# Three input tiles transposed in a row at the front of a streaming encoder step, the fourth between the first passes

## The chip, the cores and the metric

The kernel runs on one core of one Trainium2 chip. The metric is the device time of one execution in microseconds (us), as the median of several runs. One further execution is taken by the hardware profiler; every row below is from that one, with times counted from its first instruction. Engines: PE (TensorE), DVE (VectorE), ACT (ScalarE), POOL (GpSimd), SP (SyncE, which here only issues DMAs). PSUM, the accumulators' memory, has eight banks, 0 to 7.

## The reference, cut to what matters

The reference is one layer of a hybrid encoder: retention and differential attention in parallel, a convolutional feed-forward part and a gated embedding, for 1024 prompt frames and 32 sample frames of width 1024. The change lies in its first two lines:

```python
h = rms_norm(x, lp['g_mix'])     # x * rsqrt(mean(x*x) + EPS) * g_mix
z = h @ lp['w_in']
rq, rk, rv, rg, dq, dk, dv, ga, gb = jnp.split(z, SPLIT_IDX, axis=-1)
...
o_r = rms_norm(o_r).astype(x.dtype).reshape(B, T, RET_V) * jax.nn.silu(rg)
```

All is float32. The first products that the kernel makes are those for the gate `rg`.

## The kernel before, in words

**Precision.** Every product is made of three passes on numbers split into a high part (`w_hi`, `a_hi`, rounded to the fast float32 format) and a rest (`w_lo`, `a_lo`): high by high, high by low, low by high (`three`, L637 to L641). POOL splits weights (`split`, L530 to L539: one TENSOR_SCALAR for the high part, one TENSOR_TENSOR for the rest); ACT rounds the activations (L1242), and DVE takes the rest (`x_lo_part`, L1752).

**Tiles.** The 1056 frames are 9 tiles of 128 rows (the last has 32). SP loads them and the first weights in the order x0, x1, w0, x2, x3, w1, x4 to x8, w2, w3 (L455 to L464). Of each tile PE makes 8 transposes into a pair of PSUM banks (`x_transposes`, L674), chosen by `x_bank`: even tiles banks 6 and 7, odd tiles 4 and 5. DVE multiplies the pair by the gain `g_mix` into `a_pre` (`pre`, L1747), ACT rounds it into `a_hi` (L1242, semaphore `hi_done`), then copies the unscaled pair into `full` (L1244, semaphore `x_ev`), which frees the banks; DVE writes `a_lo` (L1755, `lo_done`). A tile's transposes wait until the tile two before it is copied. The last part of the scaling, the division by the root of the mean square, is applied after the products.

**Products.** A product column block `n` has three accumulators of 352 frames, banks 0, 1, 2 for even `n` and 3, 4, 5 for odd `n` (`acc`). A third `c` of the frames needs tiles up to 3(c+1) - 1, so it waits for `lo_done` to reach 3(c+1) (`first_gate`, L694). PE's order is written out by hand (L705 to L733): tiles 0 to 3, 16 passes of block 0 (`first_passes`, L685), tile 4, its remaining 8 passes, tile 5, then four half blocks of 12 matmuls with tiles 6, 7 and 8 between them, and then whole blocks. Block 1's thirds 1 and 2 use banks 4 and 5 and wait until all odd tiles are copied (`x_ev` at 8). A half block is 4 of the 8 slices of the depth (`half`).

**Behind the front.** When all tiles are copied ACT squares the 9 input tiles for the norm (L1249, `xs_done`). POOL's splits 4 and on wait for the last of these (L545), and so does DVE before it evacuates block 0 (`raw_gate`, L1770), which PE's third block awaits (`acc_free`, L730). DVE then builds nine small diagonal matrices (L1785), which nine PE products read after that block (L735 to L739). POOL's split 1 waits for `lo_done` 3, split 2 and 3 for 9 (L543).

```python
            pre(0)
            pre(1)
            x_lo_part(0)
            pre(2)
            x_lo_part(1)
            x_lo_part(2)
            for i in range(3, TILES):
                pre(i)
                if i > 3:
                    x_lo_part(i - 1)
            x_lo_part(LAST)
```

Of the kernel before, what the change touches and what calls it, by code (L numbers as in the profile page):

```python
# [22 lines left out]
P = 128  # L23
# [79 lines left out]
def rows(i):  # L103

    return P if i < LAST else NS


def kernel_program(nc, t):
    with ExitStack() as ctx:
# [89 lines left out]

        def x_bank(i):  # L200

            return 6 if i % 2 == 0 else 4

        def x_block(i):

            return ps[:, x_bank(i):x_bank(i) + 2, :].rearrange("p b (k c) -> p (b k) c", k=4)[:, :, 0:rows(i)]
# [114 lines left out]
        S = {n: sem(n) for n in names.split()}  # L321
# [314 lines left out]
        def _(pe):  # L636
# [37 lines left out]
            def x_transposes(i):  # L674

                r, src = rows(i), x_tile(i)
                pe.wait_ge(x_landed[i], 16)
                if i >= 2:
                    pe.wait_ge(S["x_ev"], i - 1)
                for k in range(KT):  # L680
                    last = pe.transpose(ps[:, x_bank(i) + k // 4, (k % 4) * P:(k % 4) * P + r],
                                        src[:, k * P:(k + 1) * P], ident[0:r, 0:r])
                last.then_inc(S["x_tr"], 1)
# [10 lines left out]
            def first_gate(n, c, k0=0, k1=KT):  # L694

                if c == 0 and k0 == 0:
                    pe.wait_ge(S["w_split"], n + 1)
                pe.wait_ge(S["lo_done"], 3 * (c + 1))
                if n == 1 and c:
                    pe.wait_ge(S["x_ev"], LAST)  # L700
                for k in range(k0, k1):
                    last = bank_piece(n, n, k, c)
                return last
# [2 lines left out]
            x_transposes(0)  # L706
            pe.wait_ge(S["const_in"], 16 * 4)
            pe.transpose(ps[:, 0, 0:26], vecs[0:26, 0, :], ident[0:26, 0:26]).then_inc(S["vec_tr"], 1)
            for i in range(1, 4):
                x_transposes(i)  # L710
            pe.wait_ge(S["gain_ev"], 1)
            half = KT // 2
            pe.wait_ge(S["w_split"], 1)
            pe.wait_ge(S["hi_done"], 3)
            first_passes(0, ((w_hi, a_hi), (w_lo, a_hi)))
            x_transposes(4)
            pe.wait_ge(S["lo_done"], 3)
            first_passes(0, ((w_hi, a_lo),), stop=True)
            x_transposes(5)
            for i, n, c, k0 in ((6, 1, 0, 0), (7, 1, 0, half), (8, 0, 1, 0)):  # L720
                first_gate(n, c, k0, k0 + half)
                x_transposes(i)
            first_gate(0, 1, half)
            first_gate(1, 1)
            first_gate(0, 2).then_inc(S["acc_done"], 1)
            first_gate(1, 2).then_inc(S["acc_done"], 1)
# [8 lines left out]
            for i in range(TILES):  # L735
                r = rows(i)
# [40 lines left out]
            j = FIRST - 1  # L777
# [5 lines left out]
            for s in range(RET_TILES + 4):  # L783
                n = s
                if n < RET_TILES:
                    h, i = divmod(n, TILES)
# [11 lines left out]
                c = s - RET_TILES  # L798
# [6 lines left out]
                n = s - 1  # L805
                if 0 <= n < RET_TILES:
                    r = rows(n % TILES)
# [7 lines left out]
                n = s - 2  # L815
                if 0 <= n < RET_TILES:
                    r = rows(n % TILES)
# [5 lines left out]
                n = s - 3  # L823
                if 0 <= n < RET_TILES:
                    h, i = divmod(n, TILES)
                    r = rows(i)
# [17 lines left out]
                n = s - 4  # L844
                if 0 <= n < RET_TILES:
                    r = rows(n % TILES)
# [110 lines left out]
            for s in range(DIFF_STEPS):  # L957
                now, turned, scored, weighed, normed = (tile_at(s, lag) for lag in range(5))
                fill = fill_at(s, 0)
                if now:  # L960
                    h, i, n = now
# [17 lines left out]
                if scored:  # L979
                    h, i, n = scored  # L980
# [8 lines left out]
                if weighed:  # L989
                    h, i, n = weighed  # L990
# [5 lines left out]
                if now:  # L996
                    h, i, n = now
# [12 lines left out]
                if weighed:  # L1010
                    h, i, n = weighed
# [12 lines left out]
                if scored:  # L1024
                    h, i, n = scored
# [5 lines left out]
                if now:  # L1031
                    h, i, n = now
# [12 lines left out]
                if turned:  # L1045
                    h, i, n = turned
                    r = rows(i)
# [7 lines left out]
                if weighed and every > 4:  # L1055
                    h, i, n = weighed
                    pe.wait_ge(S["at1_ev"], h * 4 + (i - 3))
                    weigh_v(i, 4, every).then_inc(S["pv_done"], 1)
                if normed:
                    h, i, n = normed  # L1060
                    r = rows(i)
# [171 lines left out]
        def _(act):  # L1233
# [4 lines left out]
            full_k = full[:, :].rearrange("p (k n) -> p k n", k=KT)  # L1238
            for i in range(TILES):
                r = rows(i)  # L1240
                act.wait_ge(S["pre_done"], i + 1)
                act.activation(a_hi_k[:, :, i * P:i * P + r], a_pre_k[:, :, i * P:i * P + r],  # L1242
                               ACT.Copy).then_inc(S["hi_done"], 1)
                act.copy(full_k[:, :, i * P:i * P + r], x_block(i)).then_inc(S["x_ev"], 1)  # L1244
            act.wait_ge(S["x_ev"], TILES)
            act.dma_start(xt_d.rearrange("k p n -> p k n"), full_k).then_inc(S["xt_st"], 16)
            act.wait_ge(S["lam_m"], 1)
# [33 lines left out]
            for j, k0 in enumerate(pair_k0):  # L1281
                n = pair_at[j][1]
# [455 lines left out]
        def _(dve):  # L1738
# [8 lines left out]
            def pre(i):  # L1747
                dve.wait_ge(S["x_tr"], i + 1)
                dve.tensor_tensor(a_pre_k[:, :, i * P:i * P + rows(i)], x_block(i),
                                  cols[:, 0:KT].unsqueeze(2).broadcast_to([P, KT, rows(i)]), ALU.mult).then_inc(S["pre_done"], 1)  # L1750

            def x_lo_part(i):  # L1752
                at = slice(i * P, i * P + rows(i))
                dve.wait_ge(S["hi_done"], i + 1)
                dve.tensor_tensor(a_lo_k[:, :, at], a_pre_k[:, :, at], a_hi_k[:, :, at].bitcast(F32),  # L1755
                                  ALU.subtract).then_inc(S["lo_done"], 1)

            pre(0)
            pre(1)
            x_lo_part(0)  # L1760
            pre(2)
            x_lo_part(1)
            x_lo_part(2)
            for i in range(3, TILES):
                pre(i)
                if i > 3:
# [569 lines left out]
```

## Time and profile before

| | us |
|---|---|
| median of 3 runs | 2227.97 |
| the three runs | 2226.9, 2227.97, 2228.71 |
| the profiled execution, its own time | 2227.25 |
| its span, first to last instruction | 2225.5 |
| PE busy | 2203.4 |
| DVE busy | 1092.7 |
| ACT busy | 673.9 |
| POOL busy | 666.9 |

The profiled execution's own time is 1.75 us over its span, the work around the first and last instruction, and 0.72 us under the median. In a timeline row stand the start, the duration, the engine, the line, the operation, its output and inputs, and in brackets the idle time of the engine before it and what ended that. A row with x8 is eight like instructions from the start of the first to the end of the last. Matmuls overlap, so a matmul's duration (0.32 us) is about twice the distance to the next start (0.16 us).

### The profile page before, as it was taken

How to read it: one execution, taken by the hardware profiler on the slowest of the kernel's cores; microseconds unless marked ns; L12 is line 12 of the kernel's file. 1: busy time of each engine (PE TensorE's matmuls, PEld its weight loads, DVE VectorE, ACT ScalarE, POOL GpSimd, SP SyncE). 2: the span in 40 equal slices, each digit the busy share in tenths (PEclk: the TensorE clock that was granted, in tenths of full speed). 3: DMA queues.
4: the chain of work that ended last, by engine and by line, in shares of the span. 5: the costliest groups of instructions: out<-in, count | busy, mean ns of one | idle time of the engine just before them, and what ended most of it. 6: DMA issues, size and time to landing. Idle time of an engine off the chain costs nothing.

```text
span 2225.5 us, 34024 instructions
## 1 busy us (share of the span) xinstructions
PE 2203.4 (99%) x13064; PEld 2083.2 (94%) x13064; DVE 1092.7 (49%) x2076; ACT 673.9 (30%) x1543; POOL 666.9 (30%) x368
## 2 busy tenths in 40 slices
PE   8999999999999999999999999999999999999999
PEld 8999777788898898998999999999999999999999
DVE  5212444545635456355145658666666663313432
ACT  5201333335545455355212121111111013434311
POOL 4422220230220400402251443333223326476420
PEclk9999999999999999999999999999999999999999
DMA  8622222230131300403851322212222126656311
GB/s 263 197 87 76 72 82 79 73 104 27 51 90 31 114 27 26 120 27 99 287 167 60 122 66 72 75 61 76 67 76 67 62 73 202 187 163 203 93 50 49
DMA packets 312668, 218.17 MB, mean 98 GB/s; under 512 B 16332, under 2 KB 303679, under 8 KB 312544
## 3 DMA queue, kind: packets, MB, share of 16 engines
q1 hardware_dynamic: 219802, 117.33, 18.2%
q10 hardware_dynamic: 92742, 99.15, 13.2%
q8 instruction: 82, 1.34, 0.3%
q14 instruction: 42, 0.34, 0.1%
HBM read 160.15 MB, written 56.29 MB: 97 GB/s over the span
## 4 chain that ended last, share of the span: by engine, by line
PE 89%; DVE 4%; ACT 3%; issue 2%; DMA 1%; ACTq 0%; DVEq 0%
PE ps L639 26%; PE ps L641 26%; PE ps L640 26%; PE ps L887 2%; PE ps L914 2%; ACT L1485 1%; DVE ps L1997 1%; PE ps L837 1%; PE ps L842 1%; DMA a_lo<-oa_d 1%; PE ps L839 1%; ACT L1519 1%; DVE ps L1851 1%; ACT scr L1519 1%; DVE scr L1967 1%
## 5 line engine op out<-in xcount | busy, mean ns | idle before, releaser
L639 PE MATMUL ps<-a_hi,w_hi 128*128 128x352 f32 x2920 | 946.8, 324 | 0.3 <-DMA a_lo<-oa_d 0.3
L641 PE MATMUL ps<-a_hi,w_lo 128*128 128x352 f32 x2920 | 936.7, 321 | 0.0
L640 PE MATMUL ps<-a_lo,w_hi 128*128 128x352 f32 x2920 | 936.2, 321 | 0.0
L537 POOL TENSOR_SCALAR w_hi<-w_raw 128x1024 fp32r<-128x1024 f32 x150 | 163.1, 1087 | 1419.8 <-PE ps L641 658.1
L639 PEld LDWEIGHTS ps<-a_hi,w_hi 128*128 128x128 f32 x2920 | 547.7, 188 | 3.9 <-issue 3.1
L640 PEld LDWEIGHTS ps<-a_lo,w_hi 128*128 128x128 f32 x2920 | 548.8, 188 | 0.4
L641 PEld LDWEIGHTS ps<-a_hi,w_lo 128*128 128x128 f32 x2920 | 548.3, 188 | 0.0
L539 POOL TENSOR_TENSOR w_lo<-w_raw,w_hi 128x1024 fp32r<-128x1024 f32 x150 | 364.2, 2428 | 12.5
L639 PE MATMUL ps<-w_hi,a_hi 128*128 128x384 f32 (+1 forms) x768 | 283.4, 369 | 0.0
L641 PE MATMUL ps<-w_hi,a_lo 128*128 128x384 f32 (+1 forms) x768 | 273.3, 356 | 0.0
L640 PE MATMUL ps<-w_lo,a_hi 128*128 128x384 f32 (+1 forms) x768 | 272.9, 355 | 0.0
L614 POOL TENSOR_TENSOR w_lo<-w_raw,w_hi 128x1024 fp32r<-128x1024 f32 (+1 forms) x64 | 141.4, 2243 | 73.7 <-ACT w_hi L1652 73.7
L641 PEld LDWEIGHTS ps<-w_hi,a_lo 128*128 128x128 f32 x768 | 144.1, 188 | 11.4
L640 PEld LDWEIGHTS ps<-w_lo,a_hi 128*128 128x128 f32 x768 | 144.9, 189 | 9.9
L639 PEld LDWEIGHTS ps<-w_hi,a_hi 128*128 128x128 f32 x768 | 144.5, 188 | 10.1
L2155 DVE TENSOR_TENSOR scr<-ps,scr 128x704 f32<-128x704 f32 x44 | 39.2, 891 | 131.7 <-PE ps L641 131.7
L1605 ACT ACT_TABLE_LOAD x21 | 26.9, 1283 | 253.0 <-issue 253.0
L2163 DVE COPY u_last<-scr 128x4 f32 (+1 forms) x44 | 88.6, 2014 | 5.7
L2201 DVE TENSOR_TENSOR full<-full,ps 128x352 f32 (+1 forms) x24 | 12.4, 520 | 158.0 <-PE ps L641 158.0
L1847 DVE TENSOR_TENSOR scr<-ps,full 128x128 f32<-128x128 f32 (+3 forms) x72 | 25.7, 356 | 117.0 <-ACT full L1326 115.8
L887 PE MATMUL ps<-full,scr 128*128 128x512 f32 (+4 forms) x208 | 77.6, 480 | 5.5 <-DVE full L2049 5.3
L1519 ACT ACT_TABLE_LOAD x36 | 46.2, 1283 | 109.4 <-DVE scr L1855 109.4
(228 smaller groups left out, 2398.5 us busy)
## 6 DMA issues: line engine op xcount, KB each, us to landing
w_raw<-w_in SPq DMA_DIRECT2D x64, 512.0 KB, 4.5
w_raw<-w_down SPq DMA_DIRECT2D x48, 512.0 KB, 3.9
w_raw<-w_up SPq DMA_DIRECT2D x44, 512.0 KB, 3.9
hid_d<-scr ACTq DMA_DIRECT2D x22, 512.0 KB, 2.6
w_raw<-w_down SPq DMA_DIRECT2D x24, 384.0 KB, 3.5
scr<-gates_d ACTq DMA_DIRECT2D x24, 352.0 KB, 6.3
gates_d<-full ACTq DMA_DIRECT2D x13, 528.0 KB, 2.6
xt_d<-full ACTq DMA_DIRECT2D x1, 4224.0 KB
```

The lines of the kernel that those rows point to most:

```text
L537: pool.tensor_scalar(hi, raw, 1.0, 0.0, ALU.mult, ALU.add).then_inc(S["w_hi_done"], 1)
L539: pool.tensor_tensor(lo, raw, hi.bitcast(F32), ALU.subtract).then_inc(S["w_split"], 1)
L614: pool.tensor_tensor(w_lo[:, slot, 0:words], w_raw[:, j % RAW, 0:words], w_hi[:, slot, 0:words].bitcast(F32), ALU.subtract).then_inc(S["w_ ...
L639: pe.matmul(out, lhs[0], rhs[0], start=start, stop=False)
L640: pe.matmul(out, lhs[0], rhs[1], start=False, stop=False)
L641: return pe.matmul(out, lhs[1], rhs[0], start=False, stop=stop)
L887: last = pe.matmul(ps[0:r, score_bank(m, i) + b // 512, 0:n], q_t[:, i % 2, m, 0:r], k_t[:, m, first + b:first + b + n], start=True, stop= ...
L914: last = pe.matmul(ps[0:r, 7, 0:DV], a_t[0:n, b, 0:r], v_tok[0:n, vt, :], start=b == 0, stop=b == every - 1)
L1519: act.activation(e1[0:r, 0:keys], score_rows(1, i), ACT.Exp, bias=st[0:r, 26 + b:27 + b], accum_out=st[0:r, 29 + 2 * b:30 + 2 * b]).then_i ...
L1605: act.activation(row(1, CW), row(1, CW), ACT.Silu).then_inc(S["silu_done"], 1)
L2155: dve.tensor_tensor(u[:, GAP:GAP + 2 * THIRD].rearrange("p (c n) -> p c n", c=2), src[:, 0:2, :], inv[:, 0:2 * THIRD].rearrange("p (c n) - ...
L2163: dve.tensor_copy(u_last[:, bass.ds(j + half * FT, 1), :].rearrange("p a (s w) -> p (a s) w", w=GAP), ends).then_inc(S["u_last_done"], 1)
```

## The change

`x_bank` now gives tile 0 banks 6 and 7, tile 1 banks 4 and 5, and tile 2 banks 2 and 3; tiles 3 and on stay as they were. PE transposes tiles 0, 1, 2 before the first passes, and each later tile moves one place back in its order. DVE scales tiles 0 to 2 in a row and then makes their three rests in a row. ACT rounds tiles 0 to 2 first and copies them behind. Block 1's first third, whose accumulator is bank 3, waits for tile 2's copy.

```diff
         def x_bank(i):
 
-            return 6 if i % 2 == 0 else 4
+            return (6, 4, 2)[i] if i < 3 else 6 if i % 2 == 0 else 4
...
                 pe.wait_ge(x_landed[i], 16)
-                if i >= 2:
-                    pe.wait_ge(S["x_ev"], i - 1)
+                if i >= 3:
+                    pe.wait_ge(S["x_ev"], 2 if i < 5 else i - 1)
...
                 if n == 1 and c:
                     pe.wait_ge(S["x_ev"], LAST)
+                elif n == 1:
+                    pe.wait_ge(S["x_ev"], 3)
...
-            for i in range(1, 4):
+            for i in range(1, 3):
                 x_transposes(i)
             pe.wait_ge(S["gain_ev"], 1)
             half = KT // 2
             pe.wait_ge(S["w_split"], 1)
             pe.wait_ge(S["hi_done"], 3)
             first_passes(0, ((w_hi, a_hi), (w_lo, a_hi)))
-            x_transposes(4)
+            x_transposes(3)
             pe.wait_ge(S["lo_done"], 3)
             first_passes(0, ((w_hi, a_lo),), stop=True)
-            x_transposes(5)
-            for i, n, c, k0 in ((6, 1, 0, 0), (7, 1, 0, half), (8, 0, 1, 0)):
+            x_transposes(4)
+            for i, n, c, k0 in ((5, 1, 0, 0), (6, 1, 0, half), (7, 0, 1, 0)):
                 first_gate(n, c, k0, k0 + half)
                 x_transposes(i)
             first_gate(0, 1, half)
+            x_transposes(8)
             first_gate(1, 1)
...
-                act.copy(full_k[:, :, i * P:i * P + r], x_block(i)).then_inc(S["x_ev"], 1)
+                if i >= 2:
+                    for j in range(3) if i == 2 else (i,):
+                        act.copy(full_k[:, :, j * P:j * P + rows(j)], x_block(j)).then_inc(S["x_ev"], 1)
...
-            pre(0)
-            pre(1)
-            x_lo_part(0)
-            pre(2)
-            x_lo_part(1)
-            x_lo_part(2)
+            for i in range(3):
+                pre(i)
+            for i in range(3):
+                x_lo_part(i)
             for i in range(3, TILES):
                 pre(i)
```

How this moves instructions on the engines, at three places. The names of the semaphores that PE waits for when it transposes tell the tile: `x_first1` and `x_first2` are the landings of tiles 1 and 2, `chunk_in0` is tile 3's, and so on to `chunk_in5`, tile 8's.

PE at the very front, before:

```order
L681 MATMUL ps<-ident,scr 128x128 [waits x_first1]
L681 MATMUL ps<-ident,scr 128x128 x7
L681 MATMUL ps<-ident,scr 128x128 [waits x_ev,x_first2]
L681 MATMUL ps<-ident,scr 128x128 x7
L681 MATMUL ps<-ident,scr 128x128 [waits x_ev,chunk_in0]
L681 MATMUL ps<-ident,scr 128x128 x7
L690 MATMUL ps<-a_hi,w_hi 128x352 [waits hi_done,w_split,gain_ev]
```

and of the change:

```order
L681 MATMUL ps<-ident,scr 128x128 [waits x_first1]
L681 MATMUL ps<-ident,scr 128x128 x7
L681 MATMUL ps<-ident,scr 128x128 [waits x_first2]
L681 MATMUL ps<-ident,scr 128x128 x7
L690 MATMUL ps<-a_hi,w_hi 128x352 [waits hi_done,w_split,gain_ev]
```

Tile 2 waits for its landing alone, and tile 3 has left the place before the first passes.

PE ahead of the second third of block 0, before:

```order
L641 MATMUL ps<-a_hi,w_lo 128x352
L681 MATMUL ps<-ident,x_late 128x128 [waits x_ev,chunk_in4]
L681 MATMUL ps<-ident,x_late 128x128 x7
L639 MATMUL ps<-a_hi,w_hi 128x352 [waits lo_done]
L640 MATMUL ps<-a_lo,w_hi 128x352
```

and of the change:

```order
L641 MATMUL ps<-a_hi,w_lo 128x352
L681 MATMUL ps<-ident,x_late 128x128 [waits x_ev,chunk_in3]
L681 MATMUL ps<-ident,x_late 128x128 x7
L639 MATMUL ps<-a_hi,w_hi 128x352 [waits lo_done]
L640 MATMUL ps<-a_lo,w_hi 128x352
```

The transposes directly ahead of these products are tile 6's now and were tile 7's; the products still need the rest of tile 5.

DVE from the first scaling on, before:

```order
L1749 TENSOR_TENSOR a_pre<-ps,cols 128x8x128 [waits x_tr,gain_ev]
L1749 TENSOR_TENSOR a_pre<-ps,cols 128x8x128 [waits x_tr]
L1755 TENSOR_TENSOR a_lo<-a_pre,a_hi 128x8x128 [waits hi_done]
L1749 TENSOR_TENSOR a_pre<-ps,cols 128x8x128 [waits x_tr]
L1755 TENSOR_TENSOR a_lo<-a_pre,a_hi 128x8x128 [waits hi_done] x2
L1749 TENSOR_TENSOR a_pre<-ps,cols 128x8x128 [waits x_tr] x2
L1755 TENSOR_TENSOR a_lo<-a_pre,a_hi 128x8x128 [waits hi_done]
L1749 TENSOR_TENSOR a_pre<-ps,cols 128x8x128 [waits x_tr]
L1755 TENSOR_TENSOR a_lo<-a_pre,a_hi 128x8x128 [waits hi_done]
```

and of the change:

```order
L1754 TENSOR_TENSOR a_pre<-ps,cols 128x8x128 [waits x_tr,gain_ev]
L1754 TENSOR_TENSOR a_pre<-ps,cols 128x8x128 [waits x_tr] x2
L1760 TENSOR_TENSOR a_lo<-a_pre,a_hi 128x8x128 [waits hi_done] x3
L1754 TENSOR_TENSOR a_pre<-ps,cols 128x8x128 [waits x_tr] x2
L1760 TENSOR_TENSOR a_lo<-a_pre,a_hi 128x8x128 [waits hi_done]
L1754 TENSOR_TENSOR a_pre<-ps,cols 128x8x128 [waits x_tr]
L1760 TENSOR_TENSOR a_lo<-a_pre,a_hi 128x8x128 [waits hi_done]
```

Only the first three tiles change places; from tile 3 on the rest of a tile still stands behind the scaling of the next tile, in both.

## Rows read from the trace of the kernel before

**Rows 1.** The page: span, PE's share, the chain by engine; and the core's clock

```profile
span 2225.5 us, 34024 instructions
PE 2203.4 (99%) x13064; PEld 2083.2 (94%) x13064; DVE 1092.7 (49%) x2076; ACT 673.9 (30%) x1543; POOL 666.9 (30%) x368
...
PE 89%; DVE 4%; ACT 3%; issue 2%; DMA 1%; ACTq 0%; DVEq 0%
...
core 0: 2225.5 us, clock 1.000
```

**Rows 2.** Timeline of PE, first 17 us: start, duration, engine, line, operation

```profile
8.26 1.97 PE L681 MATMUL ps<-ident,scr 128*128 128x128 f32 x8
11.95 3.55 PE L681 MATMUL ps<-ident,scr 128*128 128x128 f32 x16 [1.72 <-ACT full L1244]
16.39 0.40 PE L690 MATMUL ps<-a_hi,w_hi 128*128 128x352 f32 x1 [0.89 <-ACT a_hi L1242]
```

**Rows 3.** Timeline of DVE and of ACT, 13 to 18 us

```profile
13.93 1.22 DVE L1749 TENSOR_TENSOR a_pre<-ps,cols 128x1024 f32<-128x1024 f32 x1 [1.14 <-PE ps L681]
15.07 2.43 DVE L1755 TENSOR_TENSOR a_lo<-a_pre,a_hi 128x1024 fp32r<-128x1024 f32 x2
...
15.19 1.06 ACT L1242 ACTIVATE a_hi<-a_pre 128x1024 fp32r<-128x1024 f32 x1 [1.52 <-DVE a_pre L1749]
```

**Rows 4.** DMA issues of 2.1 to 2.5 us: KB each, us from issue to landing

```profile
scr<-x_prompt SPq DMA_DIRECT2D x1, 512.0 KB, 6.9
```

**Rows 5.** Timeline of PE, 19 to 33 us

```profile
19.02 1.04 PE L681 MATMUL ps<-ident,scr 128*128 128x128 f32 x8
...
21.17 1.04 PE L681 MATMUL ps<-ident,x_late 128*128 128x128 f32 x8
21.96 0.41 PE L639 MATMUL ps<-a_hi,w_hi 128*128 128x352 f32 x1
...
23.97 1.04 PE L681 MATMUL ps<-ident,x_late 128*128 128x128 f32 x8
...
26.77 1.03 PE L681 MATMUL ps<-ident,x_late 128*128 128x128 f32 x8
27.56 0.41 PE L639 MATMUL ps<-a_hi,w_hi 128*128 128x352 f32 x1
...
32.32 0.32 PE L639 MATMUL ps<-a_hi,w_hi 128*128 128x352 f32 x1
```

**Rows 6.** Timeline of POOL, DVE and ACT, 17 to 31 us

```profile
17.72 1.06 POOL L537 TENSOR_SCALAR w_hi<-w_raw 128x1024 fp32r<-128x1024 f32 x1 [6.01 <-DVE a_lo L1755]
18.86 2.40 POOL L539 TENSOR_TENSOR w_lo<-w_raw,w_hi 128x1024 fp32r<-128x1024 f32 x1
...
25.04 1.23 DVE L1749 TENSOR_TENSOR a_pre<-ps,cols 128x1024 f32<-128x1024 f32 x1 [0.33 <-PE ps L681]
26.18 1.22 DVE L1755 TENSOR_TENSOR a_lo<-a_pre,a_hi 128x1024 fp32r<-128x1024 f32 x1
...
30.07 0.99 ACT L1244 COPY full<-ps 128x1024 f32<-128x1024 f32 x1
```

**Rows 7.** Timeline of ACT, DVE and PE, 41 to 44 us

```profile
41.41 0.19 ACT L1249 ACTIVATION_READ_ACCUMULATOR x_late<-x_late 32x1 f32 x1
...
41.63 1.26 DVE L1773 COPY scr<-ps 128x1056 f32<-128x1056 f32 x1 [9.35 <-ACT x_late L1249]
...
43.84 0.32 PE L639 MATMUL ps<-a_hi,w_hi 128*128 128x352 f32 x1
```

**Rows 8.** Timeline of POOL and PE, 41 to 58 us; line L1785: ns min/median/max

```profile
41.78 1.06 POOL L537 TENSOR_SCALAR w_hi<-w_raw 128x1024 fp32r<-128x1024 f32 x1 [2.22 <-ACT x_late L1249]
...
53.52 2.44 POOL L539 TENSOR_TENSOR w_lo<-w_raw,w_hi 128x1024 fp32r<-128x1024 f32 x1
55.92 1.04 POOL L537 TENSOR_SCALAR w_hi<-w_raw 128x1024 fp32r<-128x1024 f32 x1
...
57.03 0.50 PE L738 MATMUL ps<-scr,ones 128*128 128x128 f32 x2
...
L1785 DVE TENSOR_SCALAR scr<-ident,u_last x9: 273/1080/2420, 46.4 to 56.0; 128x128 f32<-128x128 f32 x8, 32x32 f32<-32x32 f32 x1
```

## The prediction

> **What bounds the kernel now.** I read the page first: PE is busy for 99% of the span and 89% of the chain that ended last is PE [rows 1]. So a change at the front is worth what it does to the moment at which PE's unbroken stream begins, plus any hole it leaves in that stream. Then I read PE's timeline of the first 17 us for the holes [rows 2]. PE idles 1.72 us before tile 2's transposes, which wait until tile 0 is copied, and 0.89 us before the first passes, which wait for tile 2's rounding. Third, DVE's and ACT's timelines, for what a tile costs between its transposes and its use [rows 3, 6]. Last, everything behind the front that waits for the last tiles, up to 58 us [rows 7, 8], because a change of order moves those too.
>
> **The head.** Tile 2 landed at 9.0 us (its DMA was issued at 2.1 and took 6.9 [rows 4]), before tile 1's transposes end at 10.23 [rows 2]. With banks of its own it follows tile 1 at about 10.13 (a group's next start lies 0.1 before the modelled end), 1.82 earlier than 11.95. The steps behind it keep their distances: scaling starts 1.98 after the transposes (11.95 to 13.93), rounding 1.26 later, the first passes 1.20 later [rows 2, 3]. So they start at 10.13 + 4.44 = 14.57 in place of 16.39: **-1.82 us**.
>
> **To block 1.** The 16 passes take 2.63 (16.39 to 19.02), the transposes of one tile with the 8 passes behind 2.15 (19.02 to 21.17), the last transposes before block 1 0.79 (21.17 to 21.96) [rows 2, 5]. PE would reach block 1 at 14.57 + 2.63 + 2.15 + 0.79 = 20.14. The copies of tiles 0 to 2 stand behind three roundings now, but at 1.0 us each [rows 6] from 14.4 on they are done by 17.4, so no transposes wait for them. Block 1 waits for POOL's split 1, which follows the three rests. Tile 2's scaling starts at 12.11, the rests 1.14 later (13.93 to 15.07) at 13.25, and three at 1.2 end at 16.85; POOL starts 0.22 after that (17.50 to 17.72) and takes 3.54 (17.72 to 21.26) [rows 3, 6]. With 0.14 from the end of an instruction to PE's start (16.25 to 16.39, [rows 2, 3]) block 1 starts at 20.75, not 21.96: a wait of 0.61, and the lead is down to **-1.21 us**.
>
> **The second third of block 0.** This is where I think that the change loses. These products need the rest of tile 5. On DVE that rest stands behind the scaling of tile 6, and that waits for tile 6's transposes. Before, tile 7's transposes and a half block lay between tile 6's transposes (23.97) and these products (27.56), and the rest ended at 27.40, just under that cover [rows 5, 6]. Now each tile is transposed one place later, but the products keep their place, and tile 6 stands directly ahead of them. Tile 5 follows block 1's first half (2.01 us, 21.96 to 23.97) at 22.76. Tile 6 comes 2.80 later (23.97 to 26.77), at 25.56; its scaling starts 1.07 later (23.97 to 25.04), at 26.63; the rest of tile 5 starts 1.14 later and takes 1.22, to 28.99 [rows 5, 6]. PE would be ready at 25.56 + 0.79 = 26.35 and starts at 29.13: a hole of 2.8 us. The products are at **+1.57 us** against 27.56.
>
> **Behind tile 7.** Tile 7's transposes stand behind 12 of those products, at 29.13 + 2.01 = 31.14, where they were at 26.77: +4.37. ACT's copy of tile 7, the last tile and the nine squares follow back to back on ACT, so they move by 4.37 whole. Three waits hang on them.
> - Block 1's second third needs the copy of tile 7. It ended at 31.06 [rows 6], will end at 35.43, and PE starts at 35.57 in place of 32.32 [rows 5]: +3.25.
> - Block 2 needs DVE's evacuation of block 0, which starts when the squares are done (41.60, DVE at 41.63, 1.26 long). It ends at 47.26, PE starts at 47.40, not 43.84 [rows 7]: +3.56.
> - PE's nine small products behind block 2 need DVE's nine diagonals. Their median was 1.08 us and the longest 2.42, the shortest 0.27, for one and the same 128x128 shape [rows 8]; POOL's two operations take 1.04 and 2.44. So I read that a diagonal lasts until POOL's current operation ends. The last needed diagonal came at 57.0, with POOL's operation of 55.92 to 56.96, and PE's last products follow it [rows 8]. POOL's own row of splits started with the squares' end (41.78), so it moves by 4.37, and the diagonals with it: **+4.37**.
>
> The Trainium skill (SBUF — State Buffer, Who interferes with whom) has the rule behind this: the DVE and GpSimd share one pair of ports, held for a whole instruction, and the other fully blocks. By it the sum is +4.37; without it DVE would finish its diagonals at its own pace and the sum would be +3.56. The trace agrees with the rule, with durations that follow POOL's.
>
> From there on PE's stream is unbroken and everything is paced by it: the transfers of weights wait for POOL's splits, which wait for PE. I cost all the rest of the program at nothing. **Sum:** 2227.25 (the profiled execution's own time) + 4.37 = 2231.6; against the median, which is 0.72 higher, 2227.97 + 4.37 = **2232.3 us**. PE's instructions are the same in number and kind, so no term comes from them. A measurement of this kernel can tell about 0.2%, 4.5 us, from no change, so the forecast lies almost on that line.
>
> **A cost the trace does not show.** The first transposes ran at half pace: eight took 1.97 us at 8.26 and 1.04 at 19.02 [rows 2, 5]. The granted clock reads 1.00 over the whole run [rows 1], so I judge by pace: PE goes from the lower to the higher of its levels (1.2 and 2.4 GHz) during the sixteen transposes at 11.95, which took 3.55 where twice 1.97 would be 3.94, and the first passes ran at full pace. In the changed kernel PE works from 8.03 to 12.1, then idles 2.5 us, where before the last hole was 0.89. If the first passes start at the lower level, their 2.63 us become at most 5.26; of these 2.63 more, the wait for POOL takes in 0.61, so the price is between 0 and 2.0. I take 0, because 4.1 us of unbroken transposes are more than the 3.55 after which the pace was up before.
>
> The Trainium skill (TensorE: Matmul & The Clock Gate, Part 4) says otherwise: the upper clock does not engage for transposes, since they don't count as busy in the same way. By that the first passes would run at the lower level, before and after. The trace of before disagrees, since nothing but transposes came ahead of first passes at full pace; but how sure the rise is, it can't tell.
>
> **The rivals.**
> 1. *The pace is low at the first passes* (the rule above): +4.37 + 2.0 = +6.4 at most, 2234.3; more likely the pace recovers midway, +5.5. For it: a hole nearly three times as long, and a rise that came late before. Against it: the longer unbroken stretch. Chance 0.22.
> 2. *The diagonals are not tied to POOL's start.* DVE reaches them 1.1 us earlier in POOL's pattern than before, and could gain a slot: PE's own +3.56 stands, 2231.5. Against: the first diagonal fits between the same two POOL operations. Chance 0.14.
> 3. *Not slower: the lead is kept.* Place: the products of block 0's second third. If the rest of tile 5 were ready when PE arrives, the hole of 2.8 would not exist, tile 7 would come at about the old time, and the lead at block 1 would last: -1.21, 2226.8. It decides at 26.35 us: the rest of tile 5 must end before that. It needs DVE to be done 2.6 us sooner than its order allows, since two operations of 1.2 us stand between the end of tile 6's transposes and that point. Chance 0.04.
> 4. *The change does not do what it says*, for instance tile 2 lands late, or waits elsewhere: the landing at 9.0 leaves 1.1 us. Then the lead of 1.82 is gone before the hole, and POOL's wait with it: up to +5.8. Chance 0.05.
>
> My forecast itself has 0.55.
>
> **The numbers.** The forecast's own range is 2231.3 to 2233.2 (steps good to 0.3 us, medians to 0.7). With rivals 1 and 2 and the spread of the three runs (1.8 us) it becomes 2229.8 to 2234.6; rival 3 is left out. Over the line of 2232.4 lie half of the forecast, nearly all of rivals 1 and 4: 0.53. Within it lie the other half, rival 2 and most of rival 3: 0.44. Faster by over 0.2% would need more than the lead ever was: 0.03.
>
> **What would show it.** In the changed profile: the first passes at about 14.6; block 1's first product at 20.7 with POOL ahead of it; a hole in PE of 2.8 us ending near 29.1 with DVE's rest as its releaser; another of about a microsecond before 35.6, ended by ACT's copy; the squares ending near 46; the nine small products ending near 62, and the span longer by that same shift. The prediction is wrong if the second third of block 0 starts before 27.5 (then rival 3), or if the first passes' matmuls start 0.3 us apart rather than 0.16 (rival 1), or if what is lost at 62 us is not found in the span, so that something later takes it up.

## The result, and the profile after

| | before | changed |
|---|---|---|
| median, 17 runs each | 2228.42 us | 2232.34 us |
| lowest to highest | 2226.09 to 2229.67 | 2231.32 to 2236.17 |
| profiled execution: own time | 2227.25 | 2233.93 |
| its span | 2225.5 | 2232.1 |

The change makes the kernel slower by 3.9 us. The ratio is 1.0019, with a 95% interval of 1.0013 to 1.0026. The median of the kernel before is 0.45 over the 2227.97 of its first three runs. The profiled execution of the changed kernel is 1.6 us over its median and that of before 1.2 under its own, so the difference of the two spans, 6.6 us, is more than what the change costs. Where the extra comes from is part of what follows.

The page of the changed kernel, for [rows 1]:

```profile
span 2232.1 us, 34024 instructions
...
PE 89%; DVE 5%; ACT 4%; issue 2%; ACTq 0%; DMA 0%; DVEq 0%
...
core 0: 2232.1 us, clock 0.997
```

PE's timeline of the changed kernel, for [rows 2, 5, 7]. L681 are the transposes, L690 the first passes, L639 a block's matmuls:

```profile
8.41 3.67 PE L681 MATMUL ps<-ident,scr 128*128 128x128 f32 x16
14.59 0.40 PE L690 MATMUL ps<-a_hi,w_hi 128*128 128x352 f32 x1 [2.50 <-ACT a_hi L1245]
...
14.98 0.32 PE L690 MATMUL ps<-a_hi,w_hi 128*128 128x352 f32 x1
...
16.52 0.49 PE L690 MATMUL ps<-a_hi,w_hi 128*128 128x352 f32 x1
16.81 0.49 PE L690 MATMUL ps<-a_hi,w_lo 128*128 128x352 f32 x1
...
18.27 1.57 PE L681 MATMUL ps<-ident,scr 128*128 128x128 f32 x8
...
21.77 0.41 PE L639 MATMUL ps<-a_hi,w_hi 128*128 128x352 f32 x1
...
26.58 1.03 PE L681 MATMUL ps<-ident,x_late 128*128 128x128 f32 x8
30.06 0.66 PE L639 MATMUL ps<-a_hi,w_hi 128*128 128x352 f32 x1 [2.45 <-DVE a_lo L1760]
30.52 0.49 PE L640 MATMUL ps<-a_lo,w_hi 128*128 128x352 f32 x1
30.82 0.49 PE L641 MATMUL ps<-a_hi,w_lo 128*128 128x352 f32 x1
...
33.43 1.04 PE L681 MATMUL ps<-ident,x_late 128*128 128x128 f32 x8
...
37.86 0.40 PE L639 MATMUL ps<-a_hi,w_hi 128*128 128x352 f32 x1 [0.87 <-ACT full L1249]
...
49.69 0.40 PE L639 MATMUL ps<-a_hi,w_hi 128*128 128x352 f32 x1
```

Tiles 1 and 2 are transposed in one run of 3.67 us and the first passes start at 14.59, as forecast. All sixteen transposes ran at the lower pace: they start 0.21 us apart up to the last, at 11.67. Then two things go wrong. PE idles for 2.45 us until 30.06, and the bracket names DVE's rest, L1760, as what ended the wait. And the matmuls at 16.52 and at 30.52 start 0.3 us apart and last 0.49, where those at 14.98 last 0.32: PE runs at its lower level there.

DVE's and ACT's timelines of the changed kernel around the hole and behind it, for [rows 6, 7]:

```profile
27.65 1.23 DVE L1754 TENSOR_TENSOR a_pre<-ps,cols 128x1024 f32<-128x1024 f32 x1 [0.43 <-PE ps L681]
28.79 1.22 DVE L1760 TENSOR_TENSOR a_lo<-a_pre,a_hi 128x1024 fp32r<-128x1024 f32 x1
...
36.73 0.99 ACT L1249 COPY full<-ps 128x1024 f32<-128x1024 f32 x1
...
48.28 2.56 DVE L1776 COPY scr<-ps 128x1056 f32<-128x1056 f32 x2 [9.37 <-ACT x_late L1254]
```

The scaling of tile 6 and behind it the rest of tile 5 fill the time from 27.65 to 30.01. The copy of tile 7 is 6.66 later than before, and so is DVE's evacuation of block 0, which waits for the squares.

Busy time by stretch, the changed kernel; after the engines comes PEclk, the granted clock:

```profile
15.96:19.30 3.34, 3.34 (x14) 3.27 (x14) 0.79 (x1) 1.21 (x2) 2.24 (x2) 0.50 1.13 270
19.40:29.60 10.20, 8.21 (x60) 7.91 (x58) 7.88 (x7) 6.57 (x7) 1.07 (x1) 1.00 0.67 167
29.70:33.00 3.30, 2.94 (x10) 2.94 (x11) 0.31 (x1) 1.17 (x2) 0.00 (x0) 0.50 0.00 0
480.20:483.50 3.30, 3.30 (x11) 3.30 (x11) 2.43 (x5) 0.26 (x1) 3.22 (x3) 0.50 0.46 106
```

The clock is at 0.50, 1.2 GHz, in three stretches. The first begins 1.4 us behind the end of the first hole, the second inside the second hole. The third lies at 480 us, where the change alters nothing; PE had just been through small products of 32 rows.

**The ledger of the two profiled executions.** The first passes start 1.80 earlier (14.59 for 16.39). From there to block 2 the changed kernel takes 35.10 us (to 49.69), the kernel before 27.45 (16.39 to 43.84, [rows 2, 7]), so block 2 is 5.85 later. By 100 us 5.5 of it are left, and nothing changes until 470. There the third stretch at the lower clock adds 1.4. That would make 6.9, and the spans differ by 6.6; the 0.3 between I have not traced.

### The profile page after: what moved, and what is told of

It reads as the page before. It is cut to its first block, busy times and chain, and to the rows that moved or that the text cites. A ratio compares the mean times of both kernels' runs of the same rounds, so it can differ in the third digit from the quotient of the medians.

```text
span 2232.1 us, 34024 instructions
## 1 busy us (share of the span) xinstructions
PE 2206.7 (99%) x13064; PEld 2086.7 (93%) x13064; DVE 1095.5 (49%) x2076; ACT 674.0 (30%) x1543; POOL 666.2 (30%) x368
## 3 DMA queue, kind: packets, MB, share of 16 engines
q1 hardware_dynamic: 219802, 117.33, 18.2%
## 4 chain that ended last, share of the span: by engine, by line
PE 89%; DVE 5%; ACT 4%; issue 2%; ACTq 0%; DMA 0%; DVEq 0%
PE ps L639 26%; PE ps L641 26%; PE ps L640 26%; PE ps L890 2%; PE ps L917 2%; ACT L1490 1%; DVE ps L2000 1%; PE ps L840 1%; PE ps L845 1%; PE ps L842 1%; ACT L1524 1%; DVE ps L1854 1%; DVE scr L1970 1%; ACT scr L1524 1%; PE ps L908 0%
## 5 line engine op out<-in xcount | busy, mean ns | idle before, releaser
L639 PE MATMUL ps<-a_hi,w_hi 128*128 128x352 f32 x2920 | 947.6, 325 | 3.5 <-DVE a_lo L1760 2.4
L639 PEld LDWEIGHTS ps<-a_hi,w_hi 128*128 128x128 f32 x2920 | 548.2, 188 | 7.5 <-DVE a_lo L1760 3.6
L639 PE MATMUL ps<-w_hi,a_hi 128*128 128x384 f32 (+1 forms) x768 | 284.1, 370 | 0.0
L639 PEld LDWEIGHTS ps<-w_hi,a_hi 128*128 128x128 f32 x768 | 145.0, 189 | 10.0
```

The lines of the kernel that those rows point to most:

```text
L639: pe.matmul(out, lhs[0], rhs[0], start=start, stop=False)
```

## The experiments

The first four ran together on one chip, where the kernel before had a median of 2227.38 (24 runs). The changed kernel itself was not run there, so what lies between it and these four is read from the rows and from the distance to the kernel before.

**One part alone: PE's order.** The kernel before with PE's order of the changed kernel, and nothing else of it:

```diff
-            for i in range(1, 4):
+            for i in range(1, 3):
                 x_transposes(i)
...
-            x_transposes(4)
+            x_transposes(3)
             pe.wait_ge(S["lo_done"], 3)
             first_passes(0, ((w_hi, a_lo),), stop=True)
-            x_transposes(5)
-            for i, n, c, k0 in ((6, 1, 0, 0), (7, 1, 0, half), (8, 0, 1, 0)):
+            x_transposes(4)
+            for i, n, c, k0 in ((5, 1, 0, 0), (6, 1, 0, half), (7, 0, 1, 0)):
```

> The kernel before with one part of the change alone: PE's order (tiles 0 to 2, the sixteen passes, tile 3, and every later tile one place back). Banks, DVE and ACT as before. If the loss is the rest of tile 5 behind tile 6's scaling: first passes at 16.4 as before, a hole of about 2.8 us in PE ending near 30.3, tile 7's transposes near 32.3 (before 26.8), and the whole 5.6 us slower than before, about 2234.0. If the loss comes from the banks, from the scaling in a row or from the late copies on ACT (rival): no hole there, and within 1 us of before. If it is the clock alone (rival): a hole there, but a time of 1 to 2 us over before.

Measured: 2234.68, ratio 1.0038 (1.0024 to 1.0052), the slowest of all: 7.3 over the kernel before by the medians, where I expected 5.6. PE's timeline:

```profile
28.05 1.04 PE L681 MATMUL ps<-ident,x_late 128*128 128x128 f32 x8
31.54 0.43 PE L639 MATMUL ps<-a_hi,w_hi 128*128 128x352 f32 x1 [2.45 <-DVE a_lo L1756]
```

The same hole of 2.45 us with the same releaser, without any of the banks, the row of scalings or the late copies. The order alone makes this hole. In this profile ten of the first sixteen passes run at the lower pace as well (from 16.16, 0.29 us apart), and the level falls again at 480 us, so the clock has a part in the 7.3.

**The order undone.** The changed kernel with PE catching up:

```diff
             x_transposes(3)
+            x_transposes(4)
             pe.wait_ge(S["lo_done"], 3)
             first_passes(0, ((w_hi, a_lo),), stop=True)
-            x_transposes(4)
-            for i, n, c, k0 in ((5, 1, 0, 0), (6, 1, 0, half), (7, 0, 1, 0)):
+            x_transposes(5)
+            for i, n, c, k0 in ((6, 1, 0, 0), (7, 1, 0, half), (8, 0, 1, 0)):
```

> The changed kernel with three pairs of banks, scaling and rests in a row as they are, but PE catches up: tiles 3 and 4 both behind the sixteen passes, and every later tile at its place of before. If the order is the loss: no hole before the second third of block 0, tile 5's transposes wait 1.4 us for the copy of tile 3, tile 7's transposes near 27.3, block 2 starts 0.7 us later than before, and the time is 0.5 to 0.7 over before: 2229.0, 3.3 under the changed kernel. If the banks, the row or the copies are the loss (rival): no better than 2232. If the three banks kept their lead (rival): 1 us or more under before.

Measured: 2229.40, ratio 1.0008 (0.9999 to 1.0017). PE's timeline:

```profile
23.38 1.06 PE L681 MATMUL ps<-ident,x_late 128*128 128x128 f32 x8 [1.24 <-ACT full L1249]
...
29.00 1.03 PE L681 MATMUL ps<-ident,x_late 128*128 128x128 f32 x8
29.79 0.41 PE L639 MATMUL ps<-a_hi,w_hi 128*128 128x352 f32 x1
```

The products at 29.79 follow the transposes without a wait. In its place stands the expected wait for the copy of tile 3. Tile 7's transposes come at 29.00, not at 27.3, and block 2 starts at 45.94, 2.1 later than before and not 0.7: the passes fell to the lower pace (0.29 us apart from 16.15 to 18.2), with which I had not reckoned. Most of the loss is gone, and the lead of 1.8 us is gone as well. How much of the lead the banks would keep at full pace this run does not show; a version further down, with a similar order and the first hole filled, starts block 2 at 43.40, 0.4 earlier than before.

**One swap on DVE.**

```diff
             for i in range(3, TILES):
+                if i == 6:
+                    x_lo_part(5)
                 pre(i)
-                if i > 3:
+                if i > 3 and i != 6:
                     x_lo_part(i - 1)
```

> The changed kernel with one swap on DVE: the rest of tile 5 ahead of the scaling of tile 6. If the hole is the two DVE operations behind tile 6's transposes: the hole shrinks from 2.8 to about 1.2 us (what is left is rounding and rest of tile 5 themselves), the squares end 1.6 us earlier than in the changed kernel, and the time is 2230.8. If the products wait for something else (rival): hole and time as in the changed kernel, 2232.3.

Measured: 2230.39, ratio 1.0014 (1.0005 to 1.0023). PE's timeline:

```profile
26.55 1.04 PE L681 MATMUL ps<-ident,x_late 128*128 128x128 f32 x8
28.46 0.43 PE L639 MATMUL ps<-a_hi,w_hi 128*128 128x352 f32 x1 [0.87 <-DVE a_lo L1760]
```

The hole shrinks from 2.45 to 0.87, by the 1.6 expected. The time is 3.0 over the kernel before of the same chip.

**The diagonals out of POOL's way.**

```diff
                 if j == 4:
                     pool.wait_ge(S["xs_done"], TILES)
+                    pool.wait_ge(S["diag_done"], TILES)
```

> The changed kernel, but POOL's split 4 waits until DVE has made the nine diagonals. If the diagonals last as long as POOL's operations because the two engines share a port: each takes 0.3 us or less, the last is ready near 51, PE's nine small products do not wait, and the time falls by 0.8 us to about 2231.5. If the duration is DVE's own (rival): the diagonals keep their mean of 1.2 us, and the time stays at 2232.3. If POOL's splits become late by the wait (rival): PE shows holes before block 4 or later, and the time rises.

Measured: 2232.49, ratio 1.0026 (1.0016 to 1.0037). The expected 0.8 is not to be seen. On this chip the version is 5.1 over the kernel before by the medians, the changed kernel on its two chips 3.9 and 3.8, and the intervals overlap. The line of the diagonals, ns min/median/max, and PE's small products, here:

```profile
L1789 DVE TENSOR_SCALAR scr<-ident,u_last x9: 223/283/290, 49.5 to 51.0; 128x128 f32<-128x128 f32 x8, 32x32 f32<-32x32 f32 x1
...
59.64 2.28 PE L742 MATMUL ps<-scr,ones 128*128 128x128 f32 x18
```

and the same line in the changed kernel:

```profile
L1788 DVE TENSOR_SCALAR scr<-ident,u_last x9: 274/1094/2425, 52.0 to 60.3; 128x128 f32<-128x128 f32 x8, 32x32 f32<-32x32 f32 x1
```

With POOL idle a diagonal takes 0.28 us, beside POOL 1.09 (medians). So it is shown that POOL's work is what holds DVE up here. But PE's small products (the profile has two matmuls for each of the nine) take 2.28 us here, though their diagonals were ready 8 us earlier, and 2.28 in the kernel before (55.36 to 57.64) and in the changed one (61.20 to 63.48). They did not wait for the diagonals in any of them.

Why not in the changed kernel either, the timelines tell. DVE's second copy, its last diagonal and PE's last pair before:

```profile
44.04 1.26 DVE L1773 COPY scr<-ps 128x1056 f32<-128x1056 f32 x1 [1.15 <-PE ps L641]
...
55.96 1.04 DVE L1785 TENSOR_SCALAR scr<-ident,u_last 32x32 f32<-32x32 f32 x1
57.24 0.40 PE L738 MATMUL ps<-scr,ones 32*128 32x32 f32 x2
```

and the last two of these in the changed kernel:

```profile
60.27 2.34 DVE L1788 TENSOR_SCALAR scr<-ident,u_last 32x32 f32<-32x32 f32 x1
63.08 0.40 PE L741 MATMUL ps<-scr,ones 32*128 32x32 f32 x2
```

Before, DVE waited 1.15 us for PE ahead of its second copy; now both copies stand in a row (48.28, 2.56 long). So the diagonals start 5.63 later (51.99 for 46.36), although the squares end 6.7 later, and meet POOL's operations one place earlier in their row. The last diagonal ends at 62.61 in place of 57.00, 0.47 ahead of the products that read it; before it was 0.24 ahead. Had it moved by 6.7 like POOL's splits, these products would have waited about 0.6 us (an estimate from these rows).

**The clock.** The next four ran together on another chip; there the kernel before had 2228.84 (33 runs). First the changed kernel unaltered:

> The changed kernel once more, unaltered, as the measure for the others of this call. About 3.9 us over the kernel before. If its level falls at a fixed pattern, the profile shows the first passes again partly at the lower pace, and block 2 starting some 5.8 us later than before; if that was chance, 3.6 us later.

Measured: 2232.64, ratio 1.0021 (1.0012 to 1.0030). The first passes again fell to the lower pace (15.7 to 19.1), but the second hole was not followed by one, nor was there one at 480. From the first passes to block 2 it took 33.75 us, 1.35 less than in the first profile.

Then the same kernel with its holes filled by work that nobody reads:

```diff
+            def keep_busy(count):
+                for _ in range(count):
+                    pe.transpose(ps[:, 1, 0:P], x_tile(2)[:, 0:P], ident[:, :])
...
             for i in range(1, 3):
                 x_transposes(i)
+            keep_busy(11)
...
                 x_transposes(i)
+                if i == 6:
+                    keep_busy(20)
```

> The changed kernel with 11 more transposes into an unused bank in PE's hole before the first passes and 20 in the hole before the second third of block 0; they fill the holes and delay nothing. If the idle holes cost the clock's upper level: no matmul of the front at 0.3 us spacing, block 2 starts 3.6 us later than before rather than 5.8, and the time is 1 to 2 us under the changed kernel. If transposes do not keep the level up, as the clock page's rule has it (rival): pace and time as in the changed kernel. If the level is chance (rival): no difference beyond 0.5 us.

Measured: 2230.74, ratio 1.0010 (1.0001 to 1.0019): 1.9 under the unaltered one on the same chip, and 1.9 over the kernel before. PE's timeline:

```profile
12.47 1.45 PE L709 MATMUL ps<-ident,scr 128*128 128x128 f32 x11
15.17 0.40 PE L690 MATMUL ps<-a_hi,w_hi 128*128 128x352 f32 x1 [1.26 <-ACT a_hi L1252]
...
26.84 2.35 PE L709 MATMUL ps<-ident,scr 128*128 128x128 f32 x20
29.46 0.43 PE L639 MATMUL ps<-a_hi,w_hi 128*128 128x352 f32 x1 [0.27 <-DVE a_lo L1767]
...
47.74 0.40 PE L639 MATMUL ps<-a_hi,w_hi 128*128 128x352 f32 x1
```

From the first passes to block 2 no matmul ran at the lower pace (clock 1.000 over the run). From the first passes to block 2 it took 32.57 us; my prediction's steps, which left the clock out, make it 32.83 (14.57 to 47.40). The two kernels differ by the fillers alone. The gain comes although the constants landed half a microsecond late and the first passes started at 15.17.

To see whether the kernel before is spared, two more profiles of it, on a third chip:

> The kernel before, unaltered, one more profile. If the kernel before also loses the upper level in a typical execution (its profiled run was over a microsecond under the medians of its runs): a stretch of PE at 0.3 us spacing at the front or near 475 us, and a span over 2225.5 by what it costs. If its profile was typical (rival): no such stretch, and the span within 0.3 us.

> As the last one, a third profile of the kernel before: in one of the two at least a stretch at the lower pace, if such stretches are what spreads its times over 3.5 us.

The first (2227.60, span 2225.8) is like the known one. The second (2229.39, span 2227.6) is not. PE's timeline:

```profile
16.52 0.63 PE L690 MATMUL ps<-a_hi,w_hi 128*128 128x352 f32 x1 [0.64 <-ACT a_hi L1242]
16.95 0.49 PE L690 MATMUL ps<-a_hi,w_lo 128*128 128x352 f32 x1
17.24 0.49 PE L690 MATMUL ps<-a_hi,w_hi 128*128 128x352 f32 x1
```

and the busy time of the same stretch in both, first of the slower execution, then of the other:

```profile
16.00:21.40 5.40, 4.88 (x17) 4.84 (x18) 2.77 (x3) 3.23 (x4) 3.43 (x2) 1.00 1.13 278
```

```profile
16.00:21.40 5.40, 4.80 (x33) 4.79 (x34) 3.93 (x4) 3.32 (x4) 3.38 (x2) 1.00 1.13 280
```

The slower execution has 17 PE instructions there where the other has 33, and its block 2 starts 2.2 us later (46.21 for 44.06), with the same code. Its sixteen passes run at the lower pace from the first to the last, behind a hole of 0.64 us that the other has too (0.67). So here the level was not lost: it had not yet come up, although the transposes ahead were the same in both, to within 0.1 us. The kernel before pays for the clock too in some executions, in another way than the changed one. The PEclk column reads 1.00 in both: it shows no lower level ahead of the first change that was recorded, and the pace is what counts there.

**Versions meant to win.** Three pairs of banks, a caught-up order, POOL's split behind the diagonals (as above), 11 fillers in the first hole:

```diff
             x_transposes(3)
             pe.wait_ge(S["lo_done"], 3)
             first_passes(0, ((w_hi, a_lo),), stop=True)
             x_transposes(4)
-            for i, n, c, k0 in ((5, 1, 0, 0), (6, 1, 0, half), (7, 0, 1, 0)):
-                first_gate(n, c, k0, k0 + half)
+            for i, n, c, k0, k1 in ((5, 1, 0, 0, 1), (6, 1, 0, 1, 4), (7, 1, 0, 4, 8), (8, 0, 1, 0, 4)):
+                first_gate(n, c, k0, k1)
                 x_transposes(i)
             first_gate(0, 1, half)
-            x_transposes(8)
```

> Three pairs of banks and the row, with tile 5 after one slice of block 1, tile 6 after three more, tile 7 after the last four, so that tile 6 is scaled before PE needs the rest of tile 5; POOL's split 4 behind the diagonals; 11 filling transposes in the first hole. By the reading so far: no hole before the second third of block 0, block 2 starts within 0.4 us of before, the diagonals cost nothing, so 0 to 0.5 us under the kernel before. Rival, the three banks do cost something by themselves: 1 us or more over before.

Measured: 2227.66, ratio 0.9997 (0.9988 to 1.0006): 1.2 under before by the medians, level with it within what can be told. There is no hole before the second third of block 0, and block 2 starts at 43.40. Then PE busy from the start:

```diff
+            pe.wait_ge(S["down_free"], 8)
+            for _ in range(8):
+                pe.matmul(ps[:, 1, 0:P], ones[:, :], ones[:, :], start=True, stop=True)
             pe.wait_ge(const_landed, 16)
             x_transposes(0)
+            for _ in range(5):
+                pe.transpose(ps[:, 1, 0:P], x_tile(0)[:, 0:P], ident[:, :])
...
-            keep_busy(11)
+            keep_busy(14)
```

> As the last one, with PE made busy from 1.1 us on: 8 matmuls of ones before the first tile, 5 transposes behind tile 0 and 14 in the next hole. If the early tiles' transposes were slow for want of activity before them: tiles 1 and 2 take 1.04 rather than 1.97 us, the first passes start near 13.4, and the time is 1 to 1.7 us under the kernel before. If the level does not rise before 11 us whatever PE does (rival): as the last one. If the fillers delay tile 0 (rival): 0.5 us over the last one.

> The version with three pairs of banks, the caught-up order, POOL's split behind the diagonals and the warm start, once more, beside the last one on the same chip: 2 to 2.5 us under the kernel before, and 0.5 to 1 under the warm kernel before. If the banks bring nothing (rival): equal to it.

Measured: 2226.28, ratio 0.9991 (0.9982 to 1.0000), and again on a third chip 2226.03 against 2228.76, ratio 0.9991 (0.9982 to 1.0001). PE's timeline of the first:

```profile
1.08 3.52 PE L714 MATMUL ps<-ones 128*128 128x128 f32 x16 [1.08 <-DVE lamt L1755]
4.96 1.10 PE L682 MATMUL ps<-ident,scr 128*128 128x128 f32 x8 [0.36 <-DMA ident<-c_ident]
...
8.40 2.00 PE L682 MATMUL ps<-ident,scr 128*128 128x128 f32 x16
...
13.46 0.40 PE L691 MATMUL ps<-a_hi,w_hi 128*128 128x352 f32 x1 [1.52 <-ACT a_hi L1255]
```

Sixteen transposes take 2.00 us instead of 3.67, and the first passes start at 13.46. The medians are 2.6 and 2.7 us under the kernel before, more than the 1 to 1.7 that I expected first, but both intervals touch no change, so I call it the best version and not a shown gain.

Last, the kernel before itself with the warm start and 12 and 8 fillers in its own holes, beside the best version on that third chip:

> The kernel before (two pairs of banks, its own orders) with PE made busy from 1.1 us on and fillers in its holes. If the gain of the warm start lies in the pace of tile 2's transposes and of all that hangs on them: first passes at 15.5 in place of 16.4, block 2 earlier by 0.9, time about 1 to 2 us under the kernel before. The three pairs of banks and the new order would then be worth the remaining 0.7 us of the best version. If it needs the banks (rival): no gain.

Measured: 2227.69, ratio 0.9997 (0.9988 to 1.0006), 1.1 under before by the medians. The first passes start at 15.44 and block 2 at 42.78 in place of 43.84, 1.1 earlier for the expected 0.9. It is 1.7 over the best version by the medians, more than I expected of the banks and the order, but the two intervals overlap.

## Why the prediction was right, and where it was not

The forecast was 2232.3, a shift of 4.37, and the measurement 2232.34, a shift of 3.9. The hole and its cause were right. That the number fits to 0.1 us is in part luck: two terms were wrong in opposite directions, and the median of the kernel before came out 0.45 higher than in its first three runs.

- **The head** (14.57): 14.59. Right.
- **To block 1** (20.75): 21.77, since the passes ran at the lower pace from 15.95 on and overtook the wait for POOL. POOL's split ended at 20.46, near the 20.61 of my steps. Right but for the clock.
- **The second third of block 0**: from tile 6's transposes to these products I had 3.57 us and the trace has 3.48 (26.58 to 30.06), with the releaser named. The part alone has the same hole, the order undone has none, and the swap on DVE takes 1.6 off it. This was the core of the forecast, and it is shown.
- **Behind tile 7**: the copy and the squares moved as one with tile 7 (6.66, where I had 4.37; the rest is the clock), and block 2 by 0.8 less, as forecast. Without the lower clock the stretch from the first passes to block 2 is 32.57 us, and mine was 32.83. Right.
- **The step that failed: "PE's nine small products behind block 2 need DVE's nine diagonals", put at +4.37.** DVE is held up by POOL here (0.28 us against 1.09). The Trainium skill (SBUF — State Buffer, Who interferes with whom) says that a DVE instruction in a mode that uses both ports contends with GpSimd for a shared pair, which the first of the two holds for its whole instruction, and that TENSOR_SCALAR can enter such a mode; the durations here agree. But the products did not wait. I had read a wait into PE's last pair, which there was none of, and I moved the diagonals by as much as the squares, while they moved by 1.0 less: my second rival, which gave them a place earlier in POOL's row, came true. PE's own +3.56 at block 2 stood, and about 0.3 of the shift was even taken up by 100 us. The term was 0.8 too large.
- **The other step that failed: the clock, of which I wrote "I take 0".** The change makes a hole of 2.5 us before the first passes and one of 2.45 before the products, and in every profile with the first hole unfilled in which the level was up when the first passes began, it fell within 1.4 us of their start (five of five: the changed kernel twice, the order undone, the swap on DVE, the diagonals first). With that hole filled it fell in none of four. First passes 0.3 us apart were my own sign for the first rival, and the shift of 5.5 at 100 us in the profiled execution is what that rival called more likely. Behind the first hole it cost 1.0 at block 1 (21.77 for 20.75), within the 0 to 2.0 that I gave my first rival; of the second hole I did not think, and in the first profile the two together make 2.5 (35.10 for 32.57). Filling both holes gave 1.9 by the medians on one chip, whose intervals overlap, and 1.2 by the stretch to block 2 (33.75 for 32.57). My reason for taking 0 was the longer unbroken run of transposes. It did not even bring the level up before the hole in the changed kernel (all sixteen at the lower pace); the first passes did begin at full pace, as I had said, and lost it after eight of sixteen in the first profile.

Why the sum then still fits: against an execution of before at full pace the change costs about 3.25 at 100 us (an estimate: 3.56 less the 0.3 taken up) and the lower clock in addition, but the kernel before pays for the clock as well in some of its executions. With both holes filled the change costs 1.9 over the median of before. How large the clock's part in that median is was not measured; two of its three profiles are free of it at the front.

The fillers in the two holes (12.47 and 26.84 above) were transposes alone, the twenty of them in 2.35 us, 0.11 us apart, and PE was at its full pace behind both. The Trainium skill (TensorE: Matmul & The Clock Gate, Part 4) says that the upper clock does not engage for transposes; this trace does not agree, as [rows 2, 5] did not.

## What to carry to other kernels

When work at the front is moved one place later, look at who stands between it and its first consumer on every engine: a cover of one half block (2 us) hid the rest of tile 5 here, and losing it cost more than the earlier start brought. A start that is earlier by 1.8 us is worth less if the next wait hangs on engines that already work in a row: POOL's split took 0.6 of it in my steps. And a hole in PE can cost its length and then the pace behind it, so it is worth trying a few transposes that nobody reads: here they brought 1.9 us by the medians, with intervals that overlap.

## What the hardware showed that I had not expected

- A hole of 2.5 us sufficed to lose PE's upper level, although the level fell only after the work had begun again (15.95 for 14.59 in the first profile, 0.5 to 1.4 us after in the five). The second hole, 2.45 us long, cost the level in one of the four profiles that have it.
- The level can be lost where nothing is changed: at 480 us, behind small products, in four of the fourteen profiles, at 1.4 us each time. This and a level that comes up late at the head (2.2 us in the slower profile of the kernel before) are of the size of the spread of one kernel's times (3.6 us for the kernel before), but I did not test that they make it.
- PE's early transposes are slow for want of work before them: kept busy from 1.08 us on, it reached the full pace before 5 us in one profile of the best version, and before 8 in the other.
